# Host-packed weight pieces, x loads spread over the opening, and the sample tiles' pooling set-up moved between engines in an eight-core encoder trunk

## The chip, the cores and the metric

The kernel is one program that runs on all 8 cores of one Trainium2 chip. The cores don't talk to each other: each takes 2,048 rows of the prompt (with 32 rows ahead of them) and 4 of the 32 sample streams of 64 rows. The metric is the device time of the slowest core in microseconds (us), as the median over runs. Engines are named as in the profile: PE (matmul), DVE (VectorE), ACT (ScalarE), POOL (GpSimd), SP (the queue that issues most DMAs); ACT issues the loads of x.

## The reference, cut to what matters

```python
def pool_mixer(h, hist, pos0, w_pool, pool_scale):
    u = concatenate([hist, h], axis=1)            # hist: 15 stored rows of each sample stream
    # trailing means over windows 2, 4, 8, 16 of u, one window per group of 256 channels, minus the token
    d = ...
    out = einsum('blgc,gcd->blgd', d, w_pool)     # four 256 x 256 products
    return out * pool_scale, u[:, N - 15:]        # and the last 15 rows of u as the new state

# layer 0
x = x + pool_mixer(rmsnorm(x, norm_mix[0]), ...)
x = x + sqrelu_mlp(rmsnorm(x, norm_mlp[0]), w_up[0], w_down[0])    # (relu(h @ w_up))**2 @ w_down, 4096 wide
# layer 1
x = x + conv_mixer(rmsnorm(x, norm_mix[1]), ...)                   # 3072-wide projection, depthwise conv, 1024 x 1024
x = x + sqrelu_mlp(rmsnorm(x, norm_mlp[1]), w_up[1], w_down[1])
y = rmsnorm(x, norm_final)
```

## The kernel before, in words

x stays in SBUF for the whole run as tiles of 128 rows: tiles 0 to 15 are prompt, 16 and 17 are samples, and tile 18 (`HALO`) is 32 rows ahead of the prompt, of which 2 are carried on. The MLP and conv weights are streamed once. They are cut into 20 chunks (`CHUNKS`) of 8 pieces; a piece is 128 x 1024 floats (512 KB), loaded by SP into a staging buffer and cast by POOL to bf16 into one of two weight buffers `W` (L941, L944, L950). The first eight pieces are staged in X tiles 8 to 15, which are still free.

The order of all work is one list, `seq`, written by `plan()`. Every engine walks that list and does its own part of each step, in order, with semaphores between engines. The opening, in which layer 0's pooling and the first two MLP chunks overlap, goes in ticks. For tile t the steps are: `xload` (ACT issues the load), `pool_h` (ACT: squares, sum and 1/rms; DVE: the normalised tile `h0`), `pool_band` (PE: banded matmuls that form the windowed means, DVE and ACT each copy a half to `dTs`), `pool_mix` (PE: the product with the pooling weights `wp_p` or `wp_s`, DVE adds it to X in two halves), `norm` (ACT: the 1/rms of the MLP's norm, POOL: the scaled tile `hb`), `turn` (PE transposes `hb`, DVE copies it to `hT`). The four `up` steps of an iteration (PE, then ACT relu `r`, then DVE `aT`) need the `hT` of their tiles; `down` steps (PE, then DVE adds to X) follow. `ITS` is the list of iterations (chunk, group of tiles); `advance(n)` lets n of their steps into a tick, but stops at an `up` whose tiles are not turned yet. A tick has 0 such steps up to tick 2, 4 in ticks 3 to 6 and 7 from tick 7.

Sample tiles differ in three ways before the change. Their pooling weights `wp_s` are made by POOL in step `pool_samples` (L893, after which L897 casts the stored state to `hs`). Their normalised tile also goes out as new state, so DVE writes it in float32 to `h0f` (L776) and ACT casts that to `h0` (L692). And ACT issues the state's store (L697); the next tile's `h0f` waits for it.

Of the kernel before, what the change touches and what calls it, by code (L numbers as in the profile page):

```python
# [6 lines left out]
F32 = mybir.dt.float32  # L7
# [29 lines left out]
POOL_ORDER = list(range(18)) + [HALO]  # L37
# [51 lines left out]
def plan():  # L89
# [121 lines left out]
    xloads(HALO, 0, 1, 2, 3)  # L211
    seq.append(("pool_h", HALO))
    for tick in range(-2, n + 2):
        mlp = 0 if tick < 3 else 4 if tick < 7 else 7
        if tick + 2 < 18:
            seq.append(("pool_h", tick + 2))
# [8 lines left out]
        if 15 <= tick + 2 < 18:  # L225
            seq.append(("npool", tick + 2))
# [38 lines left out]
def raises(s):  # L265
# [48 lines left out]
def build_program():  # L314
# [197 lines left out]
    def program_pe(e):  # L512
# [9 lines left out]
        for i, s in enumerate(seq):  # L522
            kind = s[0]
            kp = C.before[i]["pe"]
            if kind == "pool_band":
# [6 lines left out]
                if t in (16, 17):  # L532
                    e.wait_ge(act_h0, due("h0c", ("pool_h", t)))
# [123 lines left out]
    def program_act(e):  # L657
# [15 lines left out]
        for i, s in enumerate(seq):  # L673
            kind = s[0]
            kp = C.before[i]["pe"]
            if kind == "xload":
# [4 lines left out]
                e.dma_start(out=X[0:rows, t, :], in_=xin[XROW[t]:XROW[t] + rows, :]).then_inc(in_x[t], 16)
            elif kind == "pool_h":
# [6 lines left out]
                if t in (16, 17):  # L689
# [70 lines left out]
    def program_dve(e):  # L760
        e.memset(epsb, EPS).then_inc(dve_set, 1)
        e.memset(hsf, 0.0).then_inc(dve_set, 1)
        for i, s in enumerate(seq):
            kind = s[0]
            kp = C.before[i]["pe"]
            if kind == "pool_h":
                t = s[1]
                rows = 32 if t == HALO else 128
                e.wait_ge(act_r0, C.before[i]["r0"] + 1)
                if t in (16, 17):  # L770
                    if t == 16:
                        e.wait_ge(in_gb0, 16)
                    e.wait_ge(out_npool, 16 if t == 16 else 48)
# [375 lines left out]
```

## Time and profile before

| | |
|---|---|
| median of 3 runs | 1406.08 us (1405.61 to 1407.31) |
| profiled execution, its own time | 1410.02 us |
| its span, on the slowest core | 1408.4 us (the cores: 1401.4 to 1408.4) |
| PE busy | 1340.5 us (95%) |
| DVE / ACT / POOL busy | 869.4 (62%) / 394.1 (28%) / 302.3 us (21%) |
| read from HBM | 97.04 MB, 76 GB/s over the span |

The share of PE is an average. Between 202 and 600 us it is 100%, so the questions are where the missing 5% lie and what PE waits for there. A matmul also takes longer while the granted clock is at 1.2 instead of 2.4 GHz; such time counts as busy.

### The profile page before, as it was taken

The page shows a single profiled execution, that of the slowest core. Times are in us where ns is not written, and L with a number is a line of the kernel's source. Part 1 is how long each engine was busy: PE and PEld are TensorE (multiplying, and loading weights), DVE is VectorE, ACT ScalarE, POOL GpSimd, SP SyncE. Part 2 cuts the span into 40 slices and gives each one's busy share as a digit, 9 for nine tenths or more (in the row PEclk, how much of TensorE's full clock was granted, in tenths as well). Part 3 has the DMA queues.
Part 4 walks back from the last instruction along what each step waited for, and adds up shares of the span by engine and source line. Part 5 has one row for each costly group of instructions (what it writes and reads, how often), then busy time and mean ns, then how long its engine had stood idle before and what let it go on. Part 6 is the DMA issues. An engine that isn't in the chain of part 4 may idle for free.

```text
span 1408.4 us, 24614 instructions; the slowest of 8 cores (1401.4 to 1408.4 us)
## 1 busy us (share of the span) xinstructions
PE 1340.5 (95%) x7344; PEld 683.2 (49%) x7344; DVE 869.4 (62%) x1414; ACT 394.1 (28%) x883; POOL 302.3 (21%) x377
## 2 busy tenths in 40 slices
PE   2699789999999999999999999999999999999997
PEld 2556545444444444454545444544444444444464
DVE  3567655555555555567777777755555555555576
ACT  4555421111111111454222224611111111111155
POOL 1621014020202012334223013512011020201023
PEclk9899999999999999999999999999999999999999
DMA  8450005230304031212222111113031130302024
GB/s 276 161 192 2 10 1 179 61 97 24 120 1 120 17 104 45 77 31 76 76 76 77 44 61 61 62 60 120 18 103 61 61 104 17 120 2 90 1 106 165
DMA packets 48444, 108.40 MB, mean 77 GB/s; under 512 B 3849, under 2 KB 17417, under 8 KB 48322
## 3 DMA queue, kind: packets, MB, share of 16 engines
q1 hardware_dynamic: 45532, 96.96, 21.6%
q10 hardware_dynamic: 2790, 9.88, 2.0%
q8 instruction: 69, 1.13, 0.3%
q14 instruction: 53, 0.43, 0.1%
HBM read 97.04 MB, written 9.79 MB: 76 GB/s over the span
## 4 chain that ended last, share of the span: by engine, by line
PE 89%; DVE 3%; ACT 3%; issue 2%; DMA 2%; POOL 1%; ACTq 0%; DVEq 0%; SPq 0%; POOLq 0%
PE ps L611 35%; PE ps L599 35%; PE ps L625 12%; PE ps L636 4%; ACT junk L663 2%; DMA psbb<-psb 2%; PE ps L587 1%; PE ps L574 1%; DVE X L832 1%; POOL hb L905 1%; POOL W L941 0%; ACT sd L666 0%; POOL hT L893 0%; DMA stage<-w_up 0%; DVE hT L815 0%
## 5 line engine op out<-in xcount | busy, mean ns | idle before, releaser
L611 PE MATMUL ps<-W,aT 128*128 128x512 bf16 x2368 | 572.2, 380 | 0.6 <-DVE aT L825 0.5
L599 PE MATMUL ps<-hT,W 128*128 128x512 bf16 (+2 forms) x2816 | 562.1, 342 | 8.9 <-DVE hT L815 8.7
L832 DVE TENSOR_TENSOR X<-ps,X 128x512 f32<-128x512 f32 (+1 forms) x736 | 480.1, 682 | 12.6 <-PE ps L611 12.2
L825 DVE TENSOR_TENSOR aT<-ps,r 128x512 bf16<-128x512 f32 (+2 forms) x352 | 209.0, 594 | 407.9 <-ACT r L717 403.8
L717 ACT ACTIVATE r<-ps 128x512 f32<-128x512 f32 (+2 forms) x352 | 182.3, 520 | 781.2 <-PE ps L599 750.0
L599 PEld LDWEIGHTS ps<-hT,W 128*128 128x128 bf16 x2816 | 274.1, 98 | 259.9 <-issue 16.1
L611 PEld LDWEIGHTS ps<-W,aT 128*128 128x128 bf16 x2368 | 228.1, 97 | 255.7 <-issue 7.7
L625 PE MATMUL ps<-hT,W 128*128 128x512 bf16 (+2 forms) x960 | 195.1, 359 | 2.4 <-DVE gT L862 2.4
L941 POOL TENSOR_SCALAR W<-stage,gcolsb 128x512 bf16<-128x512 f32 x120 | 82.2, 701 | 507.7 <-PE ps L599 419.4
L625 PEld LDWEIGHTS ps<-hT,W 128*128 128x128 bf16 x960 | 93.0, 97 | 99.1 <-issue 6.4
L905 POOL TENSOR_SCALAR hb<-X,rs 128x1024 bf16<-128x1024 f32 (+1 forms) x56 | 62.8, 1121 | 241.5 <-ACT rs L670 222.5
L663 ACT ACTIVATE junk<-X 128x1024 bf16<-128x1024 f32 (+2 forms) x93 | 97.4, 1047 | 22.5 <-DVE X L811 9.1
L944 POOL TENSOR_SCALAR W<-stage 128x1024 bf16<-128x1024 f32 x60 | 62.4, 1043 | 97.0 <-DMA stage<-w_down 48.7
L950 POOL TENSOR_SCALAR W<-stage,gcolsb 128x256 bf16<-128x256 f32 x96 | 49.2, 531 | 118.8 <-PE ps L625 58.1
L636 PE MATMUL ps<-W,gT 128*128 128x512 bf16 x288 | 70.8, 379 | 0.0
L587 PE MATMUL ps<-identb,hb 128*128 128x128 bf16 (+1 forms) x448 | 34.4, 220 | 22.6 <-POOL hb L905 20.9
L854 DVE SCALAR_TENSOR_TENSOR yb<-u,cwb,yb 128x512 f32<-128x512 f32 (+1 forms) x40 | 29.3, 734 | 37.8 <-ACT yb L743 37.8
L743 ACT ACTIVATE yb<-u,cwb 128x512 f32<-128x512 f32 (+1 forms) x40 | 27.2, 679 | 82.8 <-DVE u L849 82.8
L587 PEld LDWEIGHTS ps<-identb,hb 128*128 128x128 bf16 (+1 forms) x448 | 28.8, 99 | 37.6 <-issue 29.2
L636 PEld LDWEIGHTS ps<-W,gT 128*128 128x128 bf16 x288 | 27.2, 97 | 29.6 <-issue 2.1
L815 DVE COPY hT<-ps 128x1024 bf16<-128x1024 bf16 (+1 forms) x56 | 37.1, 663 | 6.5 <-PE ps L587 6.5
L849 DVE TENSOR_TENSOR u<-ps,v_sb 128x512 f32<-128x512 f32 (+1 forms) x40 | 25.3, 633 | 14.5 <-PE ps L625 7.9
(59 smaller groups left out, 395.1 us busy)
## 6 DMA issues: line engine op xcount, KB each, us to landing
stage<-w_up SPq DMA_DIRECT2D x60, 512.0 KB, 4.1
stage<-w_down SPq DMA_DIRECT2D x60, 512.0 KB, 4.1
stage<-w_cin SPq DMA_DIRECT2D x24, 512.0 KB, 4.1
X<-xin ACTq DMA_DIRECT2D x18, 512.0 KB, 6.5
y<-yo SPq DMA_DIRECT2D x18, 512.0 KB, 2.7
stage<-w_cout SPq DMA_DIRECT2D x8, 512.0 KB, 4.0
X<-w_up SPq DMA_DIRECT2D x4, 512.0 KB, 25.0
X<-w_down SPq DMA_DIRECT2D x4, 512.0 KB, 18.6
```

The lines of the kernel that those rows point to most:

```text
L587: mm = e.transpose(out=to[:, d, 0:R], in_=hb[b][0:R, d * 128:(d + 1) * 128], identity=ident[0:R, 0:R])
L599: mm = e.matmul(bank(kp)[:, 0:n], w_up_of(ci % 2)[:, d, fb * 128:(fb + 1) * 128], hT[:, d, c0:c0 + n], start=d == 0, stop=d == 7)
L611: mm = e.matmul(bank(kp)[0:R, :], aT[it % 2][:, fb, off:off + R], w_down_of(ci % 2)[:, fb, dh * 512:(dh + 1) * 512], start=fb == 0, stop=f ...
L625: mm = e.matmul(bank(kp + x)[:, 0:n], w_cin_of(ci % 2)[:, sec, d, jj * 128:(jj + 1) * 128], hT[:, d, c0:c0 + n], start=d == 0, stop=d == 7)
L636: mm = e.matmul(bank(kp), gT[it % 2][:, jj, off:off + 128], w_cout_of(ci % 2)[:, jj, dh * 512:(dh + 1) * 512], start=jj == 0, stop=jj == 1)
L663: e.activation(out=junk[0:rows, :], in_=X[0:rows, t, :], func=AF.Square, accum_out=ss[0:rows, col:col + 1]).then_inc(act_st, 1)
L717: e.activation(out=r_sb[kr % 2][:, 0:n], in_=bank(kp)[:, 0:n], func=AF.Relu).then_inc(act_relu, 1)
L825: e.tensor_tensor(out=aT[it % 2][:, fb, 0:n], in0=bank(kp)[:, 0:n], in1=r_sb[kr % 2][:, 0:n], op=ALU.mult).then_inc(dve_ps, 1)
L832: e.tensor_tensor(out=x, in0=bank(kp)[0:R, :], in1=x, op=ALU.add).then_inc(dve_ps, 1)
L905: e.tensor_scalar(out=hb[b][0:R, :], in0=X[0:R, t, :], scalar1=rs[0:R, col:col + 1], scalar2=1.0, op0=ALU.mult, op1=ALU.mult).then_inc(poo ...
L941: op = e.tensor_scalar(out=w_up_of(ci % 2)[:, 2 * piece + a, :], in0=st[:, a * 512:(a + 1) * 512], scalar1=gcols[:, c:c + 1], scalar2=1.0, ...
L944: op = e.tensor_scalar(out=w_down_of(ci % 2)[:, piece - 4, :], in0=st, scalar1=1.0, scalar2=1.0, op0=ALU.mult, op1=ALU.mult)
```

## The change

Four edits go together. The host packs every weight piece as one contiguous 128 x 1024 block (`wst`) and the pooling weights with each partition's 8 KB in a row. ACT issues the loads of x tiles 2 to 7 one or two to a tick instead of five tiles up front, and each after the statistics of an earlier tile. `wp_s` is made by DVE right after the first `pool_mix`, and the stored state has a step of its own (`pool_state`) on POOL, one tick earlier. For sample tiles DVE writes the bf16 `h0` directly; `h0f` for the new state is a separate DVE product in a step `npool`, and SP issues its store. With that `HALO` moves from the end of the pooling order to after tile 7, and the iteration of chunk 1 on tiles 8 to 11 changes places with that of chunk 0 on tiles 14 and 15.

```diff
-POOL_ORDER = list(range(18)) + [HALO]
+POOL_ORDER = list(range(8)) + [HALO] + list(range(8, 18))
...
-    its = [(0, p[0]), (0, p[1]), (0, p[2]), (1, 0), (0, p[3]), (0, p[4]), (1, 1), (0, p[5]), (0, p[6]), (0, p[7]),
-           (1, 2), (0, s), (1, 3), (1, s)]
+    its = [(0, p[0]), (0, p[1]), (0, p[2]), (1, 0), (0, p[3]), (0, p[4]), (1, 1), (0, p[5]), (0, p[6]), (1, 2),
+           (0, p[7]), (0, s), (1, 3), (1, s)]
...
-    xloads(HALO, 0, 1, 2, 3)
+    xloads(HALO, 0, 1)
     seq.append(("pool_h", HALO))
...
+        if -2 <= tick < 3:
+            xloads(*[[2, 3], [4], [5], [6], [7]][tick + 2])
...
-        if 15 <= tick + 2 < 18:
-            seq.append(("npool", tick + 2))
+        if tick == 0:
+            seq.append(("pool_weights_s",))
...
+        if 0 <= tick + 1 < n and POOL_ORDER[tick + 1] in (15, 16, 17):
+            seq.append(("npool", POOL_ORDER[tick + 1]))
+        if 1 <= tick < 4:
+            pieces(0, *[[0, 1], [2, 3, 4], [5, 6, 7]][tick - 1])
+        if tick == 3:
+            seq.append(("pool_state",))
...
-                if t in (16, 17):
-                    e.wait_ge(pe_ps, due("pe", ("pool_band", t - 3), 2))
-                    e.wait_ge(dve_h0, due("h0", s))
-                    e.copy(out=h0_of(t), in_=h0f).then_inc(act_h0, 1)
...
-                    e.wait_ge(out_npool, 16 if t == 16 else 48)
-                    if t == 17:
-                        e.wait_ge(act_h0, 1)
-                    e.scalar_tensor_tensor(out=h0f, in0=X[:, t, :], scalar=rs[:, t:t + 1], in1=gb0,
+                    e.wait_ge(in_gb0, 16)
+                    e.scalar_tensor_tensor(out=h0_of(t), in0=X[:, t, :], scalar=rs[:, t:t + 1], in1=gb0,
...
+            elif kind == "pool_weights_s":
+                for g in range(4):
+                    for cb in range(2):
+                        op = e.tensor_tensor(out=wp_s[:, g, cb, :], in0=wpf[:, 2 * g + cb, :],
+                                             in1=psb[:, g * 256:(g + 1) * 256], op=ALU.mult)
+                op.then_inc(dve_wp, 1)
...
-        e.dma_start(out=wpf, in_=w_pool.rearrange("g (c p) d -> p (g c) d", p=128)).then_inc(in_wpool, 16)
+        e.dma_start(out=wpf, in_=w_pool).then_inc(in_wpool, 16)
...
+                e.dma_start(out=staged(k), in_=wst[k]).then_inc(in_first[k] if k < 8 else in_stage[k % 2], 16)
```

How this moves instructions shows in the order of each engine. First DVE in the opening, from the pooling weights of the prompt on (`h_2_69` is the normalised tile 2, the X rows are the additions of `pool_mix`, hT is where `wp_s` lives). Before:

```order
L793 SCALAR_TENSOR_TENSOR wp_p<-wpf,gcolsb,psbb 128x256 x8
L781 TENSOR_SCALAR h_2_69<-X,rs 128x1024
L803 CAST dTs_75<-ps 128x512
L811 TENSOR_TENSOR X<-ps,X 128x512 x2
L781 TENSOR_SCALAR h_3_70<-X,rs 128x1024
L803 CAST dTs_74<-ps 128x512
L811 TENSOR_TENSOR X<-ps,X 128x512 x2
```

And of the change:

```order
L791 SCALAR_TENSOR_TENSOR wp_p<-wpf,gcolsb,psbb 128x256 x8
L769 TENSOR_SCALAR h_2_69<-X,rs 128x1024
L801 CAST dTs_75<-ps 128x512
L811 TENSOR_TENSOR X<-ps,X 128x512 x2
L782 TENSOR_TENSOR hT<-wpf,psbb 128x256 x8
L769 TENSOR_SCALAR h_3_70<-X,rs 128x1024
L801 CAST dTs_74<-ps 128x512
```

Eight products now stand between the additions for tile 0 and those for tile 1. On POOL the same part begins with the casts of pieces (W rows, two to a piece) before:

```order
L941 TENSOR_SCALAR W_45<-X,gcolsb 128x512 x2
L905 TENSOR_SCALAR hb_53<-X,rs 128x1024
L941 TENSOR_SCALAR W_45<-X,gcolsb 128x512 x4
L905 TENSOR_SCALAR hb_54<-X,rs 128x1024
L941 TENSOR_SCALAR W_45<-X,gcolsb 128x512 x2
```

And of the change:

```order
L899 TENSOR_SCALAR hb_53<-X,rs 128x1024
L933 TENSOR_SCALAR W_45<-X,gcolsb 128x512 x4
L899 TENSOR_SCALAR hb_54<-X,rs 128x1024
L933 TENSOR_SCALAR W_45<-X,gcolsb 128x512 x4
L936 TENSOR_SCALAR W_45<-X 128x1024
```

Piece 0 moved behind the first `hb`, and four casts instead of two stand between the second `hb` and the end of the `up` pieces. Second, PE around the transposes of tiles 8 and 9 (identb rows), behind which the `up` steps of tiles 8 and 9 stand. Before, from the `pool_mix` that comes ahead of the transpose of tile 9:

```order
L574 MATMUL ps<-wp_p,dTs_74 128x256 x8
L611 MATMUL ps<-W_46,aT_50 128x512 x4
L599 MATMUL ps<-hT,W_45 128x256 x8
L611 MATMUL ps<-W_46,aT_50 128x512 x4
L587 MATMUL ps<-identb,hb_53 128x128 x8
L611 MATMUL ps<-W_46,aT_50 128x512 x4
L599 MATMUL ps<-hT,W_45 128x256 x8
```

And of the change, from the `pool_mix` ahead of the transpose of tile 8 to that of tile 9:

```order
L598 MATMUL ps<-hT,W_45 128x256 x8
L610 MATMUL ps<-W_46,aT_50 128x512 x4
L586 MATMUL ps<-identb,hb_53 128x128 x8
L610 MATMUL ps<-W_46,aT_50 128x512 x4
...
L573 MATMUL ps<-wp_p,dTs_75 128x256 x8
L586 MATMUL ps<-identb,hb_54 128x128 x8
L598 MATMUL ps<-hT,W_45 128x256 x8
```

The tick of tile 9's transpose has no `up` and no `down` ahead of it any more, only the sixteen banded matmuls (left out at the dots) and one `pool_mix`. Third, ACT at the first sample tile (r rows are relus). Before:

```order
L663 ACTIVATE junk,ss<-X 128x1024
L666 ACTIVATE sd<-ss,epsb 128x1
L670 ACTIVATE rs<-sd 128x1
L692 CAST h_0_67<-h0f 128x1024
L663 ACTIVATE junk,ss<-X 128x1024
L666 ACTIVATE sd<-ss,epsb 128x1
L670 ACTIVATE rs<-sd 128x1
L704 CAST dTs_75<-ps 128x512
L717 ACTIVATE r_51<-ps 128x256
L697 DMA npool<-h0f 15x1024 x2
```

And of the change:

```order
L662 ACTIVATE junk,ss<-X 128x1024
L665 ACTIVATE sd<-ss,epsb 128x1
L669 ACTIVATE rs<-sd 128x1
L662 ACTIVATE junk,ss<-X 128x1024
L665 ACTIVATE sd<-ss,epsb 128x1
L669 ACTIVATE rs<-sd 128x1
L696 CAST dTs_75<-ps 128x512
L709 ACTIVATE r_51<-ps 128x256
```

The cast from `h0f` and the stores are gone from ACT; the statistics of tile 16 and those of the MLP's norm stand back to back.

## Rows read from the trace of the kernel before

**Rows 1.** Windows: stretch, its length, busy us of each engine, PEclk, DMA share, GB/s.

```profile
0.00:28.00 28.00, 4.14 (x33) 2.81 (x34) 7.60 (x15) 10.50 (x24) 0.20 (x4) 1.00 0.87 264
28.00:82.00 54.00, 38.42 (x326) 28.59 (x325) 30.64 (x50) 27.36 (x69) 30.90 (x38) 0.81 0.64 209
82.00:139.00 57.00, 55.55 (x439) 34.84 (x437) 41.56 (x71) 29.22 (x71) 8.34 (x8) 1.00 0.17 62
139.00:202.00 63.00, 50.80 (x364) 31.18 (x363) 37.52 (x65) 24.12 (x58) 7.92 (x7) 0.93 0.03 6
202.00:600.00 398.00, 398.00 (x1980) 188.82 (x1979) 225.32 (x365) 77.16 (x149) 76.33 (x104) 1.00 0.25 75
```

**Rows 2.** The chain of work that ended last, opening: start, us, what.

```profile
2.45 21.60 DMA psbb<-psb
24.63 2.86 DVE wp_p L793 x7
27.84 1.88 PE ps L574 x8
...
39.91 1.87 PE ps L599 x8
```

**Rows 3.** DMA queues from 8 to 14 us: packets, MB, share of time.

```profile
q10 hardware_dynamic: 351, 1.31, 62.8%
q1 hardware_dynamic: 520, 0.55, 36.2%
```

**Rows 4.** Loads by line: SP's fourth piece, then the last two of the state.

```profile
L983 SPq DMA_DIRECT2D X<-w_up x1: 1343/1343/1343, 12.4 to 12.4; - x1
DMA to landing us min/median/max: 23.8/23.8/23.8
...
L969 SPq DMA_DIRECT2D hsf<-spool x2: 496/679/862, 28.8 to 29.7; - x2
DMA to landing us min/median/max: 10.7/12.6/14.4
```

**Rows 5.** Timeline of DVE, ACT and POOL in the opening.

```profile
30.42 0.74 DVE L781 TENSOR_SCALAR h<-X,rs 128x1024 bf16<-128x1024 f32 x1
32.59 0.69 DVE L811 TENSOR_TENSOR X<-ps,X 128x512 f32<-128x512 f32 x1 [0.16 <-PE ps L574]
39.47 1.32 DVE L781 TENSOR_SCALAR h<-X,rs 128x1024 bf16<-128x1024 f32 x1
...
34.58 1.04 ACT L663 ACTIVATE junk<-X 128x1024 bf16<-128x1024 f32 x1
...
36.79 1.11 POOL L905 TENSOR_SCALAR hb<-X,rs 128x1024 bf16<-128x1024 f32 x1
50.58 1.12 POOL L905 TENSOR_SCALAR hb<-X,rs 128x1024 bf16<-128x1024 f32 x1 [5.78 <-ACT rs L670]
62.46 1.12 POOL L905 TENSOR_SCALAR hb<-X,rs 128x1024 bf16<-128x1024 f32 x1 [1.32 <-ACT rs L670]
```

**Rows 6.** The page's costliest groups, casts of an `up` piece.

```profile
L941 POOL TENSOR_SCALAR W<-stage,gcolsb 128x512 bf16<-128x512 f32 x120 | 82.2, 701 | 507.7 <-PE ps L599 419.4
```

**Rows 7.** Waits of PE, 28 to 82 us: total, times, longest.

```profile
PE ps L587 <- POOL hb L905: 12.6, 5, 3.9
```

**Rows 8.** Waits of PE, 139 to 202 us.

```profile
PE ps L587 <- POOL hb L905: 6.0, 3, 3.1
PE ps L599 <- DVE hT L815: 4.5, 3, 2.7
```

**Rows 9.** Timeline of ACT, DVE and PE at the first sample tile.

```profile
147.30 1.04 ACT L692 CAST h<-h0f 128x1024 bf16<-128x1024 f32 x1 [3.35 <-DVE h0f L776]
...
145.94 1.27 DVE L776 SCALAR_TENSOR_TENSOR h0f<-X,rs,gb0b 128x1024 f32<-128x1024 f32 x1
...
155.78 1.80 PE L599 MATMUL ps<-hT,W 128*128 128x256 bf16 x8 [2.69 <-DVE hT L815]
160.05 1.04 PE L599 MATMUL ps<-hT,W 128*128 128x256 bf16 x8
```

More of the change, by code:

```diff
@@ L214, in plan @@
         mlp = 0 if tick < 3 else 4 if tick < 7 else 7
-        if tick + 2 < 18:
-            seq.append(("pool_h", tick + 2))
+        if tick + 2 < n and POOL_ORDER[tick + 2] != HALO:
+            seq.append(("pool_h", POOL_ORDER[tick + 2]))
+        if -2 <= tick < 3:
+            xloads(*[[2, 3], [4], [5], [6], [7]][tick + 2])
         normed(tick - 1)
@@ L271, in raises @@
         r["r0"] = 1
-        r["h0"] = 2 if s[1] == 15 else 1
-        r["h0c"] = 1 if s[1] in (16, 17) else 0
+        r["h0"] = 1
+    elif kind == "npool":
+        r["np"] = 1
     elif kind == "norm":
@@ L807, in program_dve @@
                 R = ROWS[t]
+                if t in (15, 16, 17):
+                    e.wait_ge(dve_np, due("np", ("npool", t)))
                 for dh in range(2):
@@ L888, in program_pool @@
             kind = s[0]
-            if kind == "pool_samples":
-                e.wait_ge(in_wpool, 32)
-                for g in range(4):
-                    for cb in range(2):
-                        op = e.tensor_tensor(out=wp_s[:, g, cb, :], in0=wpf[:, 2 * g + cb, :],
-                                             in1=psb[:, g * 256:(g + 1) * 256], op=ALU.mult)
-                op.then_inc(pool_wp, 1)
+            if kind == "pool_state":
                 e.wait_ge(in_spool, 64)
@@ L965, in program_sp @@
             kind = s[0]
-            if kind == "pool_samples":
+            if kind == "pool_state":
                 e.wait_ge(dve_set, 2)
@@ L974, in program_sp @@
             elif kind == "piece":
-                ci, piece = s[1:]
-                what, l, q = CHUNKS[ci]
                 k = C.before[i]["w"]
-                st = staged(k)
-                landed = in_first[k] if k < 8 else in_stage[k % 2]
                 if k >= 10:
                     e.wait_ge(pool_w, k - 1)
-                if what == "mlp" and piece < 4:
-                    e.dma_start(out=st.rearrange("p (a f) -> p a f", a=2),
-                                in_=w_up[l, 2 * piece * 128:(2 * piece + 2) * 128, q * 512:(q + 1) * 512]
-                                .rearrange("(a p) f -> p a f", p=128)).then_inc(landed, 16)
-                elif what == "mlp":
-                    r0 = q * 512 + (piece - 4) * 128
-                    e.dma_start(out=st, in_=w_down[l, r0:r0 + 128, :]).then_inc(landed, 16)
-                elif piece < 6:
-                    sec, half = piece // 2, piece % 2
-                    c0 = sec * 1024 + q * 256
-                    e.dma_start(out=st.rearrange("p (a f) -> p a f", a=4),
-                                in_=w_cin[4 * half * 128:(4 * half + 4) * 128, c0:c0 + 256]
-                                .rearrange("(a p) f -> p a f", p=128)).then_inc(landed, 16)
-                else:
-                    r0 = q * 256 + (piece - 6) * 128
-                    e.dma_start(out=st, in_=w_cout[r0:r0 + 128, :]).then_inc(landed, 16)
+                e.dma_start(out=staged(k), in_=wst[k]).then_inc(in_first[k] if k < 8 else in_stage[k % 2], 16)
+            elif kind == "npool":
+                t = s[1]
+                e.wait_ge(dve_np, due("np", s))
+                for o, r0 in {15: [(0, 113)], 16: [(1, 49), (2, 113)], 17: [(3, 49), (4, 113)]}[t]:
+                    e.dma_start(out=npool_d[o, :, :], in_=h0f[r0:r0 + 15, :]).then_inc(out_npool, 16)
             elif kind == "conv_state_in":
@@ L1039, in build_program, with _pieces @@
     return nc
+def _pieces(w_up, w_down, w_cin, w_cout):
+    out = []
+    for kind, l, q in CHUNKS:
+        if kind == "mlp":
+            up = w_up[l, :, q * 512:(q + 1) * 512].reshape(4, 2, 128, 512)
+            out += [up[k].transpose(1, 0, 2).reshape(128, 1024) for k in range(4)]
+            out += [w_down[l, q * 512 + k * 128:q * 512 + (k + 1) * 128, :] for k in range(4)]
+        else:
+            cin = w_cin.reshape(2, 4, 128, 3, 4, 256)
+            for sec in range(3):
+                out += [cin[half, :, :, sec, q].transpose(1, 0, 2).reshape(128, 1024) for half in range(2)]
+            out += [w_cout[q * 256 + k * 128:q * 256 + (k + 1) * 128, :] for k in range(2)]
+    return np.stack(out)
 def _bands(core):
```

68 lines of the change are left out of this document (26 added, 42 removed).

## The prediction

> **What bounds the kernel now.** I read the windows first, since the share of PE is an average. They show PE busy for all 398 us from 202 to 600 us; no edit of this change touches what limits that stretch, which is the matmuls themselves. What is open lies before it: PE stands idle 28.0 - 4.1 = 23.9 us up to 28 us, 54.0 - 38.4 = 15.6 us from 28 to 82 us, 1.5 us from 82 to 139 us, and 63.0 - 50.8 = 12.2 us from 139 to 202 us [rows 1]. Since PE is full afterwards, every microsecond by which the `up` of the sample tiles at about 200 us comes sooner is a microsecond of the end. The question is one of three places, and each has its own view.
>
> The opening: the chain starts with one DMA, the broadcast pool scale `psb`, asked for at 2.45 us and landed 21.6 us later, at 24.05. Then DVE makes `wp_p` until 27.5 and PE does the first `pool_mix`; the first `up` starts at 39.91 us [rows 2]. The DMA queues say why it takes so long: between 8 and 14 us ACT's queue (q10) moved 1.31 MB and SP's (q1) 0.55 MB, in 351 and 520 packets [rows 3]. ACT's x tiles go in packets of 3.7 KB on average, SP's, the pooling weights ahead of `psb`, in packets of 1.1 KB, and SP gets 30% of the bytes.
>
> The end of the opening: the list of waits from 139 to 202 us has 6.0 us in three waits for POOL's `hb` and 4.5 us in three for DVE's `hT` [rows 8]. The timeline shows where they begin: ACT stands 3.35 us before its cast of `h0f`, which waits for DVE [rows 9], and the MLP norm of tile 13 stands behind that cast on ACT.
>
> **The opening, worked out.** Ahead of `psb` and with it SP asks for 162 + 16 + 1024 + 512 KB = 1.76 MB, the same as before. The change gives the pooling weights long rows, and ACT asks for 1.18 MB first, the next tiles one by one. With packets of equal size SP should get half of the 0.31 MB/us that [rows 3] show, 0.155 instead of 0.092. The 1.05 MB of pooling weights then take 6.8 instead of 11.4 us: `psb` lands 4.6 us sooner, at about 19.4 us. Bounds: no gain, if the sharing doesn't go by packets; and if ACT's later tiles took nothing, 2.94 MB at 0.31 MB/us from 2.5 us is 12.0 us, a gain of 12. I take 4.6, since the x tiles 2 and 3 are asked for at about 9 us and compete from then on.
>
> The Trainium skill (DMA: Bandwidth & Descriptors, Specifications) says that transfers reach line rate from 512 B on. By this the old 1.1 KB packets were long enough, and the packing would buy no rate; the rows of the two queues show their shares and don't decide it. With it the gain in this term would be nothing; that is a rival below.
>
> After `psb` the path is longer than before. DVE makes `wp_s` right behind the additions for tile 0: eight products at 2.86 / 7 = 0.41 us [rows 2], 3.3 us. Everything DVE does for tile 1 comes after. Before, the addition for tile 1 ended at 33.28 and ACT came to tile 1's norm at 34.58, so 1.3 us of slack cover a part [rows 5]: 2.0 us remain. What waits behind it is ACT's norm of tile 1, then POOL's `hb`, the transpose and the first `up`. On POOL four casts instead of two stand between this `hb` (36.79 to 37.90) and the first `up` at 39.91: four casts of 0.70 us [rows 6] are 2.8 us against the 2.0 us that the transpose and copy take, 0.8 us more. Sum: the first `up` moves by -4.6 + 2.0 + 0.8 = **-1.8 us**, to 38.1. The fourth piece landed at 12.4 + 23.8 = 36.2 us [rows 4]; with two casts after it (1.4 us) that allows an `up` at 37.6 even if it lands no sooner, so it is nearly the next bound, but not above it. The bounds of the term are +2.8 (nothing gained at `psb`) and -9.2, cut to about -6 by the piece, if that comes 4 us sooner.
>
> One edit could cost more: while POOL works, DVE is slower, 1.32 us for an `h0` at 39.47 against 0.74 at 30.42 [rows 5]. The Trainium skill (SBUF — State Buffer, SBUF: two separate sides) says why: a DVE operation with two SBUF inputs and a POOL operation hold a shared port pair one at a time, and the other waits. The new `wp_s` products have two SBUF inputs, and `hb` of tile 0 (1.1 us) falls beside them. By the rule 1.1 us would be added to the sum; I leave them out.
>
> Taking `wp_s` from POOL (later in the opening) I cost at nothing: after it, `hb` still waited 1.32 us for ACT's statistics at 62.46 [rows 5], so POOL was not what ended last. The 15.6 us of idle from 28 to 82 us stay, because the loop ACT, POOL, PE, DVE in ticks with few steps is not touched. In the chunks after 202 us PE is full, so contiguous pieces give nothing there. The `npool` stores stand on SP ahead of the pieces of chunk 2, which are then asked for at about 180 instead of 84 us, still before 202, when they can first be cast: nothing.
>
> **The middle.** `HALO` goes after tile 7, so tiles 8 and 9 come a tick later, and in the tick of tile 9's transpose `advance` finds no step: PE has two `down` halves, a transpose, the banded product and one `pool_mix` after the last `up`, some 3.9 us. The way round is longer: from the start of one set of statistics on ACT (34.58) to the start of its `hb` on POOL (36.79) it is 2.2 us [rows 5], with the set of the next `pool_h` ahead of it about 4.0, then `hb` 1.1, and some 0.5 for the relu and the hand-overs, 5.6 us. So PE waits 1.7 us for `hb`, and then about 0.9 us for `hT` (the two shorter of the three such waits in [rows 8] make 4.5 - 2.7 = 1.8 us). A tick without steps cost up to 3.9 us in the wait for `hb` [rows 7]. With 1.4 us for a slower clock after it (below) I take 4.0 us, less the 1.1 us by which the old place before tile 8 and 9's `up` was idle already (the 1.5 us of this stretch [rows 1]): **+2.9 us**. Bounds: 0 and +6.
>
> **The sample tiles.** Between 139 and 202 us 12.2 us are idle, and after the long waits matmuls ran at 1.2 GHz: eight of an `up` took 1.80 us at 155.78 and 1.04 at 160.05 [rows 9]. A mean granted clock of 0.93 over 63 us [rows 1] is 8.8 us at the lower level, in which 4.4 us of full-speed work are lost; together 16.6 us. In the change ACT's cast of 1.04 us and its wait of 3.35 are gone, twice, so the waits for `hb` close (6.0, and the 1.4 behind them). `HALO` is no longer last. The 512-wide `up` steps of tiles 8 to 11 lie in the ticks of tiles 15 to 17, each with twice the work of a 256-wide one, which is more than a tick's loop leaves open. What stays: the `hT` of tile 13 stands directly before its `up` and behind DVE's additions, as before; I keep its 2.7 us. And the one before the sample tiles' own `up`, 0.9 us. With 1.8 us for the lower clock this is 5.4 us: **-11.2 us**. DVE gets the two `h0f` products on top (1.27 us each [rows 9]), on an engine busy for 37.5 of 63 us [rows 1]; they delay additions, not `up` steps that are ready. Bounds: -5 (only the waits for `hb` go) and -15.
>
> **Sum.** -1.8 + 2.9 - 11.2 = -10.1 us. On the profiled execution's own 1410.0 us this is 1399.9; that execution lies 3.9 us above the median of the runs, 1406.1, so the forecast is **1396 us**.
>
> **The rivals.** (1) *The load of `psb` doesn't come sooner.* The queues may share by something other than packets. Against it: 520 and 351 packets in the same 6 us. Then the first `up` comes 2.8 us later than before, and the time is 1406.1 + 2.8 + 2.9 - 11.2 = 1400.6 us. This is also where the skill's 512 B rule leads. (2) *More closes than I count.* The stall in the middle is covered and `psb` lands at 16: -5 + 1 - 13, 1389 us. (3) *The sample tiles gain nothing, as DVE takes ACT's place.* DVE has five products where it had three, and its additions free the banks of PE. For it: the 4.5 us for `hT` [rows 8]. Then -1.8 + 2.9 and about -2: 1405 us, within 0.2%. (4) *Slower: the stored state holds POOL.* Step `pool_state` now stands on POOL ahead of the `hb` of tile 3 (before at 50.58 [rows 5]), and waits for four loads of 60 KB that SP asks for behind all eight pieces. They landed by 29.7 + 14.4 = 44.1 us [rows 4]; the `hb` is wanted from about 1.8 us sooner than then, 48.8. Each microsecond later is one on the path; the whole is slower by over 0.2% (2.8 us) only past 48.8 + 10.1 + 2.8 = 61.7 us. With 66 us the time is 1396 + 17 = 1413. Against it: the load is on a queue whose bytes don't grow.
>
> **How the numbers follow.** The forecast has 0.55, rival 1 0.20, rival 2 0.11, rival 3 0.09, rival 4 0.05. Faster by over 0.2% (2.8 us, about what a measurement of this kernel can tell) holds the first three and a bit of the fourth case: 0.88. Within 0.2%: 0.07. Slower: 0.05. The range reaches from rival 2 to just past rival 1: 1389 to 1402 us, leaving out some 2 in 10.
>
> **What would show it.** The landing of `psb` at 17 to 21 us instead of 24.05; the first `up` at 36 to 40; a new wait of PE for `hb` and `hT` before the `up` of tiles 8 and 9, 2.5 us together; idle time of PE in the 63 us before the sample tiles' `up` down from 12.2 to about 4 us; that `up` at about 189 instead of 199 us. I am wrong if PE has idle time after this point that it did not have, if waits for `hT` behind DVE's new products exceed 5 us, or if the first `up` is not before 41.

## The result and the profile after

The changed kernel takes 1391.61 us (median; 1390.98 to 1392.21) beside 1406.69 us of the kernel before on the same chip: a ratio of 0.9892, 95% interval 0.9875 to 0.9910, 15.1 us less. The forecast of 1396 was 4.4 us too high; the range held it. In some executions of the experiments below one die had a lower granted clock; the times given are of the others, and where such a run went into a ratio (a3_wps_pool, o1_best, o3_best_five, o4_best_four) its interval is wide and its time in the table too high.

The windows of the profiled execution (core 6, span 1390.5 us), with the columns of [rows 1]:

```profile
0.00:28.00 28.00, 8.84 (x69) 6.25 (x69) 14.36 (x30) 14.60 (x33) 2.81 (x6) 1.00 0.90 285
28.00:82.00 54.00, 43.26 (x368) 30.04 (x366) 32.80 (x57) 27.61 (x69) 28.05 (x32) 0.84 0.73 223
82.00:139.00 57.00, 53.78 (x441) 34.45 (x440) 41.31 (x72) 29.05 (x72) 7.21 (x6) 0.97 0.06 20
139.00:202.00 63.00, 58.68 (x385) 35.12 (x383) 43.97 (x71) 21.15 (x51) 12.28 (x13) 0.97 0.18 48
202.00:600.00 398.00, 398.00 (x2002) 189.01 (x2000) 226.96 (x367) 84.85 (x168) 77.41 (x101) 1.00 0.24 72
```

PE gained 4.7 us up to 28 us, 4.8 to 82 and 7.9 in the last stretch before 202, and lost 1.8 in the middle. Behind 202 it is full, as before. These are the slowest cores of the two executions, and they account for themselves: 15.6 us more of busy time before 202, and 2.4 us of full-speed work that the clock gives back (worked out below), make 18.0 us; the spans differ by 17.9.

The DMA queues from 8 to 14 us answer to [rows 3]:

```profile
q1 hardware_dynamic: 415, 1.35, 70.8%
q10 hardware_dynamic: 125, 0.45, 26.4%
```

SP's queue now gets 75% of the bytes, not 30%. Of the page's DMA issues, the two in front (KB each, us to landing):

```profile
wpf<-w_pool SPq DMA_DIRECT2D x1, 1024.0 KB, 10.5
psbb<-psb SPq DMA_DIRECT2D x1, 512.0 KB, 12.9
```

`psb`, issued at 2.46, lands at 15.4; in [rows 2] that was 24.05. Core 7 of [rows 2] was one of the later ones: over the cores `psb` landed at 21.2 to 25.3 us before (median 23.0) and at 14.3 to 15.4 now (median 15.1). It no longer stands in the chain. There the second x load does, and behind it POOL:

```profile
8.90 8.73 DMA X<-xin
...
20.61 1.88 PE ps L573 x8
...
27.51 2.89 POOL W L933 x4
...
31.71 2.71 POOL W L933 x4
...
34.65 1.44 PE ps L598 x6
```

The first `up` starts at 34.65 us instead of 39.91. DVE and POOL beside each other at tile 0 (timeline of both: start, us), and the `hb` after that:

```profile
23.20 2.77 DVE L782 TENSOR_TENSOR hT<-wpf,psbb 128x256 bf16<-128x256 f32 x8
...
25.39 2.13 POOL L899 TENSOR_SCALAR hb<-X,rs 128x1024 bf16<-128x1024 f32 x1 [24.70 <-ACT rs L669]
30.61 1.12 POOL L899 TENSOR_SCALAR hb<-X,rs 128x1024 bf16<-128x1024 f32 x1
```

The first `hb`, which begins while the new `wp_s` products run, takes 2.13 us in place of 1.12. The waits of PE from 28 to 82 us ([rows 7]) and from 139 to 202 us ([rows 8]), and its timeline at the three places that the prediction names:

```profile
PE ps L586 <- POOL hb L899: 7.5, 4, 3.9
...
PE ps L598 <- DVE hT L815: 4.2, 2, 2.9
```

```profile
105.57 0.61 PE L586 MATMUL ps<-identb,hb 128*128 128x128 bf16 x8 [1.76 <-DVE X L811]
107.33 1.74 PE L598 MATMUL ps<-hT,W 128*128 128x256 bf16 x8 [1.15 <-DVE hT L815]
147.64 1.11 PE L598 MATMUL ps<-hT,W 128*128 128x256 bf16 x8 [2.90 <-DVE hT L815]
184.94 1.04 PE L598 MATMUL ps<-hT,W 128*128 128x258 bf16 x8 [1.31 <-DVE hT L815]
```

The stall at tiles 8 and 9 is there, 1.76 + 1.15 us. The view names DVE's addition for the first of them; POOL's `hb` (104.20 to 105.32 us) ended only 0.2 us before that addition:

```profile
104.20 1.12 POOL L899 TENSOR_SCALAR hb<-X,rs 128x1024 bf16<-128x1024 f32 x1 [5.91 <-ACT rs L669]
```

The waits for `hb` of the sample tiles' ticks are gone; two waits for `hT` stay. Of the signs that the prediction gave, `psb` (15.4 for 17 to 21) and the first `up` (34.65 for 36 to 40) came earlier than stated. PE's idle time in the last 63 us is 4.3 us for about 4, and the sample tiles' `up` starts at 184.94 us for about 189.

To compare all kernels, these are medians over the cores: the first `up`, PE's waits of 0.3 us or more from there to the `up` of tiles 8 and 9 (stretch A), and from there to the sample tiles' `up` (stretch B). The wait for `hT` directly before the `up` of tiles 8 and 9 is in neither; it is 1.15 us before and after the change and 1.86 in b2 and o2. The time is the ratio's, on 1406.7 us. a4, b1 and b2 have the opening of the change, and their first `up` lies 0.3 to 0.5 us before its 34.7, so smaller differences in that column say nothing.

| kernel | first up | A | B | ratio, 95% interval | time |
|---|---|---|---|---|---|
| before | 39.1 | 10.7 | 12.5 | 1 | 1406.7 |
| after | 34.7 | 10.7 | 4.2 | 0.9892 [0.9875, 0.9910] | 1391.6 |
| a1_pack_only | 32.1 | 10.8 | 12.8 | 0.9953 [0.9939, 0.9967] | 1400.1 |
| a2_x_upfront | 34.1 | 9.2 | 4.2 | 0.9884 [0.9866, 0.9902] | 1390.4 |
| a3_wps_pool | 33.9 | 12.0 | 4.2 | 0.9912 [0.9868, 0.9955] | 1394.3 |
| a4_old_order | 34.3 | 10.3 | 8.0 | 0.9930 [0.9914, 0.9946] | 1396.9 |
| b1_h0f_cast | 34.4 | 9.9 | 5.5 | 0.9911 [0.9897, 0.9925] | 1394.2 |
| b2_six_steps | 34.2 | 10.0 | 1.7 | 0.9848 [0.9834, 0.9862] | 1385.3 |
| b3_wps_late | 34.1 | 10.6 | 4.2 | 0.9896 [0.9882, 0.9910] | 1392.1 |
| o1_best | 32.1 | 10.8 | 4.2 | 0.9878 [0.9855, 0.9902] | 1389.5 |
| c1_before_six | 38.5 | 11.1 | 8.5 | 0.9970 [0.9959, 0.9982] | 1402.5 |
| o2_best_six | 32.2 | 9.3 | 1.7 | 0.9830 [0.9817, 0.9843] | 1382.8 |
| o3_best_five | 32.5 | 9.7 | 0.7 | 0.9849 [0.9801, 0.9898] | 1385.5 |
| o4_best_four | 32.1 | 14.6 | 0 | 0.9850 [0.9823, 0.9877] | 1385.6 |

### The profile page after: what moved, and what is told of

Its sections match the earlier page's. It is cut to its first block, busy times and chain, and to the rows that moved or that the text cites. A ratio compares the mean times of both kernels' runs of the same rounds, so it can differ in the third digit from the quotient of the medians.

```text
span 1390.5 us, 24611 instructions; the slowest of 8 cores (1384.4 to 1390.5 us)
## 1 busy us (share of the span) xinstructions
PE 1337.8 (96%) x7344; PEld 682.0 (49%) x7344; DVE 873.9 (63%) x1424; ACT 392.2 (28%) x881; POOL 299.9 (22%) x369
## 4 chain that ended last, share of the span: by engine, by line
PE 92%; ACT 2%; DVE 2%; issue 1%; DMA 1%; POOL 1%; ACTq 0%; DVEq 0%; POOLq 0%
PE ps L610 36%; PE ps L598 36%; PE ps L624 12%; PE ps L635 4%; PE ps L586 2%; ACT junk L662 1%; DMA X<-xin 1%; PE ps L573 1%; POOL hb L899 0%; DVE X L832 0%; POOL W L933 0%; ACT sd L665 0%; DVE hT L815 0%; PE ps L552 0%; DVE yb L854 0%
## 5 line engine op out<-in xcount | busy, mean ns | idle before, releaser
L662 ACT ACTIVATE junk<-X 128x1024 bf16<-128x1024 f32 (+2 forms) x93 | 97.4, 1047 | 15.1 <-DMA X<-xin 7.9
L586 PE MATMUL ps<-identb,hb 128*128 128x128 bf16 (+1 forms) x448 | 34.4, 220 | 14.7 <-POOL hb L899 12.4
L849 DVE TENSOR_TENSOR u<-ps,v_sb 128x512 f32<-128x512 f32 (+1 forms) x40 | 25.3, 633 | 14.8 <-PE ps L624 10.0
## 6 DMA issues: line engine op xcount, KB each, us to landing
wpf<-w_pool SPq DMA_DIRECT2D x1, 1024.0 KB, 10.5
```

The lines of the kernel that those rows point to most:

```text
L586: mm = e.transpose(out=to[:, d, 0:R], in_=hb[b][0:R, d * 128:(d + 1) * 128], identity=ident[0:R, 0:R])
L662: e.activation(out=junk[0:rows, :], in_=X[0:rows, t, :], func=AF.Square, accum_out=ss[0:rows, col:col + 1]).then_inc(act_st, 1)
```

## The experiments

**a1: only the packing.** The kernel before, with the host's layout of the weight pieces and the pooling weights and SP's two kinds of load as in the change.

```diff
-        e.dma_start(out=wpf, in_=w_pool.rearrange("g (c p) d -> p (g c) d", p=128)).then_inc(in_wpool, 16)
+        e.dma_start(out=wpf, in_=w_pool).then_inc(in_wpool, 16)
...
+                e.dma_start(out=st, in_=wst[k]).then_inc(landed, 16)
```

> The kernel before with one part of the change: weight pieces and pooling weights packed by the host. Theory A (packing lets SP's queue take a larger share against ACT's x tiles): psb lands at 16 to 19 us instead of 21 to 25, the first up comes some 4 us sooner, and the time is 1402 to 1403 us against 1406.7. Rival B (only the later requests for x do it): psb lands as before, 1406 to 1407 us. Nothing after the first up should change under either.

Measured: 1398.6 to 1400.4 us. Its chain and its queues from 8 to 14 us, with x asked for up front as before (core 7):

```profile
2.44 13.42 DMA psbb<-psb
...
32.55 1.03 PE ps L596 x8
```

```profile
q1 hardware_dynamic: 196, 1.04, 53.2%
q10 hardware_dynamic: 197, 0.74, 43.4%
```

The packing alone brings `psb` from 24.05 to 15.9 us and the first `up` from 39.1 to 32.1. It is the whole gain of the opening and more: the other edits give some 2.6 us of it back. A and B are those of before, so nearly all of it comes through, 6.6 us. Rival B is out; theory A had the landing right and the gain too small by some 2 us.

**a2: x up front.** The changed kernel with its x loads asked for as before.

```diff
-    xloads(HALO, 0, 1)
+    xloads(HALO, 0, 1, 2, 3)
...
-        if -2 <= tick < 3:
-            xloads(*[[2, 3], [4], [5], [6], [7]][tick + 2])
...
+        if -2 <= tick < 2:
+            xloads(tick + 6)
```

> The changed kernel with x tiles 2 and 3 asked for up front again and 4 to 7 at the end of a tick as before. Theory A: packed pieces keep most of the gain, psb at 17 to 19 us, first up at 35 to 36 us instead of 34.7, 1391.5 to 1393 us. Rival B: the requests for x were the cause, psb at 21 us or later, first up at 38, 1395 us or more.

Measured: 1387.8, 1389.8 and 1392.5 us, `psb` at about 15.8 (median over the cores, 15.1 in the change) and the first `up` at 34.1. Rival B is out. Spreading the x loads brings nothing that can be measured; the intervals overlap.

**a3: `wp_s` on POOL again**, in the new step `pool_state`.

```diff
-        if tick == 0:
-            seq.append(("pool_weights_s",))
...
             if kind == "pool_state":
+                e.wait_ge(dve_wp, 1)
+                for g in range(4):
+                    for cb in range(2):
+                        op = e.tensor_tensor(out=wp_s[:, g, cb, :], in0=wpf[:, 2 * g + cb, :],
+                                             in1=psb[:, g * 256:(g + 1) * 256], op=ALU.mult)
```

> The changed kernel with wp_s made by POOL in the pool_state step instead of by DVE in the opening. Theory C (the products on DVE cost the opening 2.0 us for DVE's queue and 1.0 us for the first hb, which took 2.13 instead of 1.12 us beside them; POOL has slack later): first up at 32 to 33 us, 1389 to 1390 us. Rival D (POOL's 5.5 us there were what held the ticks from 52 to 75 us): first up sooner all the same, but the waits for hb in those ticks grow by 2 to 4 us, and the time is 1392 to 1394 us.

Measured: 1390.2 to 1393.4 us, median 1391.8, the time of the change. First `up` 0.8 us sooner, and then PE waits longer for tile 3's `hb` (timelines of POOL and PE, core 0):

```profile
39.14 5.98 POOL L885 TENSOR_TENSOR hT<-wpf,psbb 128x256 bf16<-128x256 f32 x8
45.07 1.03 POOL L889 CAST hs<-X 128x1024 bf16<-128x1024 f32 x1
46.09 1.12 POOL L897 TENSOR_SCALAR hb<-X,rs 128x1024 bf16<-128x1024 f32 x1
...
47.45 1.01 PE L584 MATMUL ps<-identb,hb 128*128 128x128 bf16 x8 [4.76 <-POOL hb L897]
```

The same eight products take 5.98 us on POOL and 2.77 on DVE, and on POOL they end shortly before `hb`, with only the cast of the stored state between. What the first `up` gains is lost again in A (12.0 for 10.7). That is rival D's mechanism at about half its size; theory C's gain did not come.

**a4: the old order.** `HALO` last, and the old places of the two iterations.

```diff
-POOL_ORDER = list(range(8)) + [HALO] + list(range(8, 18))
+POOL_ORDER = list(range(18)) + [HALO]
...
-    its = [..., (0, p[5]), (0, p[6]), (1, 2),
-           (0, p[7]), (0, s), (1, 3), (1, s)]
+    its = [..., (0, p[5]), (0, p[6]), (0, p[7]),
+           (1, 2), (0, s), (1, 3), (1, s)]
```

> The changed kernel with HALO at the end of the pooling order and the old order of iterations. Theory E (the order carries a third of the gain: an early tick without statistics of a new tile, 1.7 us, and the last two waits, 3.7 us and their slower clock, less the new stall of 1.8 us at tile 9): 1395 to 1398 us. Rival F (the separate state product carries the end by itself, the order only trades one stall for another): 1391 to 1393 us.

Measured: 1395.1 to 1399.4 us. Its waits from 139 to 202 us (core 0):

```profile
PE ps L586 <- POOL hb L899: 3.1, 1, 3.1
PE ps L598 <- DVE hT L815: 3.1, 3, 1.3
PE ps L586 <- DVE X L811: 1.9, 1, 1.9
```

Without the cast B is 8.0, with cast and stores (a1) 12.8; with the new order it is 4.2. So some 4.8 us of waits went with the sample tiles' own product and 3.8 with the order, as theory E has it. The split depends on which comes first (b1). The one wait of 3.1 us for `hb` is `HALO`'s.

**b1: cast and stores on ACT again**, in the new order.

```diff
-                    e.scalar_tensor_tensor(out=h0_of(t), in0=X[:, t, :], scalar=rs[:, t:t + 1], in1=gb0,
+                    e.scalar_tensor_tensor(out=h0f, in0=X[:, t, :], scalar=rs[:, t:t + 1], in1=gb0,
...
+                    e.copy(out=h0_of(t), in_=h0f).then_inc(act_h0, 1)
```

> The changed kernel with one part undone: the full-precision h0 of the sample tiles is again made first, cast to bf16 by ScalarE, and stored from ScalarE's queue, while order, packing, pooling weights and stored state stay as changed. Question: of the idle time between the up of tiles 8/9 and that of the sample tiles (12.5 us before, 4.2 after, 8.0 with the old order), what did the new product for tiles 16 and 17 save? Theory A (a tick of a sample tile is late because its h0 passes DVE, ScalarE's cast of 0.9 us and two waits for stores, as rows 9 show): idle there 7 to 9 us, the sample up 3 to 4.5 us later, time 1394.5 to 1396. Rival B (these ticks have slack in the new order, HALO's tick having been taken out of the row behind them, and the 4 us come from the order alone, which leaves nothing for the cast): idle 4.2 to 5, time 1391 to 1392.5. The opening is the same in both: first up at 34.3.

Measured: 1393.68 us. Its waits from 139 to 202 us (core 0):

```profile
PE ps L599 <- DVE hT L823: 3.2, 2, 1.9
PE ps L587 <- POOL hb L907: 2.7, 2, 2.3
```

Between the two theories: 2.1 us by the medians, 1.3 in B, and the intervals of the ratios just overlap. One wait for `hb` of 2.3 us comes back, and the 2.9 us for `hT` become 1.9. The direct product is worth about half of what A gave it once the order is changed. Taken this way round, the order closes 7.3 us of B (12.8 in a1 to 5.5) and the product 1.3.

**b2: six steps per tick** in ticks 7 to 12, for seven.

```diff
-        mlp = 0 if tick < 3 else 4 if tick < 7 else 7
+        mlp = 0 if tick < 3 else 4 if tick < 7 else 6 if tick < 13 else 7
```

> The changed kernel with one number changed: six steps of the first chunk's work are laid between the steps of the pooling in each tick from tick 7 to tick 12, instead of seven. PE then comes to the up of tiles 8 and 9 with more pooling ticks behind it, so the two hidden states that it waited for (1.76 us for hb's X and 1.15 us for hT) are ready. Theory A (the stall is a matter of place: the up stood one tick too early): these two waits fall from 2.9 us to under 0.6, nothing new opens, time 1388.5 to 1390. Rival B (what bounds these ticks is the work of a tick on ScalarE, POOL and DVE, at about 7.5 us a tick; less matmul work in a tick only moves the idle time into the ticks): waits between first up and the up of tiles 8/9 stay at 10 to 12 us in sum, and the waits before the up of tiles 12/13 stay, time 1391 to 1393.

Measured: 1384.81 us, better than A gave. Windows (core 2):

```profile
82.00:139.00 57.00, 54.57 (x451) 34.97 (x449) 43.56 (x76) 32.51 (x81) 8.92 (x7) 1.00 0.06 20
139.00:202.00 63.00, 61.27 (x407) 36.08 (x406) 45.23 (x76) 19.11 (x45) 13.08 (x15) 1.00 0.22 63
```

The two waits at tiles 8 and 9 (2.9 us) became one of 1.86 for `hT`, not the 0.6 of theory A; the one of 2.90 before the `up` of tiles 12 and 13 became 1.3, that of the sample tiles 0.44. And the granted clock is 1.00 from 82 to 202 us, on all eight cores, where the change has 0.97 on most: 6% of 120 us less at 1.2 GHz, which is some 3.6 us of full-speed work. That is more than half of the gain.

**b3: `wp_s` on DVE, but in tick 3.**

```diff
-        if tick == 0:
-            seq.append(("pool_weights_s",))
...
         if tick == 3:
             seq.append(("pool_state",))
+            seq.append(("pool_weights_s",))
```

> The changed kernel with the eight products of the sample tiles' pooling weights still on VectorE, but in tick 3, beside the copy of the stored state, instead of tick 0, in front of the first weight casts. Theory A (they lie on the path to the first up: they hold VectorE 2.8 us, and beside them GpSimd's first hb took 2.13 us in place of 1.12): hb of tile 0 back to 1.1 us, first up 1.0 to 2.5 us sooner (32 to 33.5 for 34.6), nothing lost in tick 3 more than 1 us, time 1389.5 to 1390.5. Rival B (the first up is bound by the weight pieces, which land and are cast at their own pace: piece 8 is cast at 32 to 33 us whatever stands ahead): first up moves by under 0.5 us, and in tick 3 the 2.8 us on VectorE delay a hidden state that PE waits for: time 1391.5 to 1393.

Measured: 1391.86 us, the time of rival B. `hb` of tile 0 is short again, as theory A has it (timeline of POOL, core 3), but the first `up` is only 0.6 us sooner:

```profile
25.52 1.12 POOL L898 TENSOR_SCALAR hb<-X,rs 128x1024 bf16<-128x1024 f32 x1 [24.83 <-ACT rs L668]
26.61 3.12 POOL L932 TENSOR_SCALAR W<-X,gcolsb 128x512 bf16<-128x512 f32 x4
29.84 1.12 POOL L898 TENSOR_SCALAR hb<-X,rs 128x1024 bf16<-128x1024 f32 x1
```

**c1: the kernel before with six steps** in ticks 7 to 12 (the edit of b2).

> The kernel before with one number changed: six steps of the first chunk's work per tick from tick 7 to 12 instead of seven. Question: is part of what the change's new order gains only the spreading of the same work over more ticks, which this number does too? Theory A (the waits of the sample tiles' ticks come from there being too little work left for them, so any postponing helps): idle between the up of tiles 8/9 and the sample up falls from 12.5 to 7 to 9 us, time 1400 to 1403. Rival B (the waits for hb there come from the cast and the stores on ScalarE, as the prediction has it for two of them, whatever work is left): idle 11.5 to 12.5 us, time 1405.5 to 1407.

Measured: 1401.5 to 1404.2 us, ratio 0.9970 [0.9959, 0.9982]. The waits from 110 us to the sample tiles' `up` are 8.5 us in sum, as A has it (core 7):

```profile
PE ps L587 <- POOL hb L905: 6.7, 3, 3.1
PE ps L599 <- DVE hT L815: 1.3, 2, 0.7
PE ps L587 <- DVE aT L825: 0.5, 1, 0.5
```

But only those for `hT` close; those for `hb` stay at 6.7 us, as B says. They need the edits to the sample tiles' path and the order.

**o1: a combination.** x up front, `wp_s` in tick 3, `pool_state` in tick 4, and the pieces from tick 0.

```diff
-        if 1 <= tick < 4:
-            pieces(0, *[[0, 1], [2, 3, 4], [5, 6, 7]][tick - 1])
+        if 0 <= tick < 4:
+            pieces(0, *[[0], [1, 2], [3, 4], [5, 6, 7]][tick])
```

> A version put together from what the first four runs showed: the changed kernel, with x asked for up front as before (staggering gave nothing), the first chunk's weight pieces asked for and cast from tick 0 on, as before (with the packing alone, first up came at 32.1 that way), the sample tiles' pooling weights on VectorE in tick 3, and the copy of the stored state in tick 4. The order of PE's work is that of the changed kernel. Theory A (the opening's gain of the packing and the sample tiles' gain of the reordering add up): first up at 32 to 32.5, waits up to the up of tiles 8/9 10 to 11 us, waits from there to the sample up about 4.2 us, time 1388.5 to 1389.5. Rival B (what starts sooner waits longer, because hb of tiles 1 to 3 still stands behind the same eight casts on GpSimd and the middle ticks are bound by their own chain): first up at 32 to 33, but waits up to 8/9 of 12 to 13 us, time 1391 to 1392.

Measured: 1386.8, 1387.0, 1387.0 and 1389.2 us. First `up` at 32.1 with A at 10.8 and B at 4.2: the two gains add. Against b3 and a2 (34.1 each) the place of the pieces is worth 1.4 to 2.0 us, as each of these two was 0.6 us before the change.

**o2, o3, o4: this with six, five and four steps** in ticks 7 to 12.

> Two versions in one: the earlier weight pieces and later pooling weights (first up at 32.05 where the changed kernel has 34.7) with six steps per tick in ticks 7 to 12 (waits between the up of tiles 8/9 and the sample up of 1.7 us where the changed kernel has 4.2). Theory A (both gains lie in different stretches and add): first up at 32, waits up to 8/9 10 to 11 us, then 1.7, time 1382 to 1383. Rival B (the early start is waited away, since the ticks around 45 to 75 us are bound by the chain of ScalarE and GpSimd): waits up to 8/9 at 12 us or more, time 1384.5 to 1385.5.

> As the version with six steps per tick, but with five. Theory A (six was not yet the least that covers a tick's chain; the hT wait of 1.86 us at the up of tiles 8/9 goes too, and more work is left for the last ticks): time 1380 to 1382. Rival B (with five steps, some 5 us of matmul work beside 2 us of pooling work, a tick is shorter on PE than its chain on ScalarE, GpSimd and VectorE, and each of the six ticks waits 0.5 to 1 us for hb): waits between first up and 8/9 up 12 us or more, time 1384 to 1388.

> As the version with five steps per tick in ticks 7 to 12, but with four, the number that ticks 3 to 6 have. With five, PE waited 0.74 us once between 72 us and 202 us and was busy in all of the 63 us from 139 to 202, so there is nothing left to win behind 82 us but that one wait. Theory A (a tick's own chain on ScalarE, GpSimd and VectorE is the floor: about 5.6 us by the prediction's rows, against 2 us of pooling work and four steps of 0.85 to 1.7 us each on PE): the ticks with 256-wide steps wait for hb or hT again, 0.5 to 1.5 us each, waits between 82 and 139 us of 3 to 6 us, time 1382 to 1385, against 1379.6 with five. Rival B (the chain has slack at four as well, only ticks 3 to 6 wait because the eight casts stand in them): no new wait over 0.5 us, time 1379 to 1380.5.

Measured: o2 1382.8 to 1383.5 us in five runs, theory A. o3 1379.4 and 1379.8 us, theory A and better (ratio 0.9849 [0.9801, 0.9898]). o4 1384.3, 1384.4 and 1387.9 us, theory A (0.9850 [0.9823, 0.9877]). The last two stretches of o3 (core 0) and the waits from 72 to 139 us of o3 and o4 (core 0) show the turning point:

```profile
82.00:139.00 57.00, 56.26 (x473) 36.94 (x472) 46.85 (x79) 34.83 (x87) 9.02 (x8) 1.00 0.05 19
139.00:202.00 63.00, 63.00 (x401) 36.59 (x400) 44.63 (x76) 16.02 (x37) 15.33 (x18) 1.00 0.28 82
```

```profile
PE ps L586 <- DVE X L811: 0.7, 1, 0.7
```

```profile
PE ps L586 <- POOL hb L899: 4.4, 4, 1.3
```

With five, PE is busy in all 63 us. With four, PE waits for `hb` in four ticks, which fits a chain of ACT and POOL that is longer than PE's work of a tick. o3 is the fastest version, 12 us under the change, but that stands on two runs.

## Why the prediction was right, and where it wasn't

The sum had -1.8 (opening), +2.9 (middle) and -11.2 (sample tiles). By the table, the first `up` moved by -4.4 us, waits in A by 0.0, waits in B by -8.3. The clock adds: by the prediction's own reckoning, 0.81 to 0.84 over 54 us gives back 1.6 us of full-speed work, 1.00 to 0.97 over 57 us costs 1.7, 0.93 to 0.97 over 63 us gives 2.5. Together -4.4 + 0.0 - 8.3 - 2.4 = -15.1 us, which is the measured difference. That it fits to the tenth is luck: the waits are medians over the cores, the clock is that of the slowest ones. By the medians of the eight cores' clocks (0.855 to 0.87, 1.00 to 0.97, 0.94 to 0.97) it gives back 1.0 us, and 1.4 of the 15.1 us are assigned to nothing. The forecast's sum, -10.1 us, was short by 5.0: 2.6 us in the opening, 1.2 in the middle, where an earlier wait closed, and 1.6 of clock up to 82 us, which it kept as it was, less 0.4 that the sample tiles didn't give.

**"`psb` lands 4.6 us sooner, at about 19.4 us"** was mis-sized: 8.7 us sooner. The pooling weights ahead of it took 10.5 us to landing, where they had 14.8, which is 4.3 us and what the step worked out. It left out that `psb` itself, behind them on the same queue, took 7.2 us more in the kernel before (1.99 + 14.8 = 16.8 to 24.05) and 2.9 in the change (12.5 to 15.4). Two loads in a row were cheaper, and only one was counted. Why `psb` itself came faster, with the same bytes in the same layout, stays open. From 17 to 24 us SP's queue moved 1.29 MB in the kernel before, over twice what `psb` has, so loads behind it moved beside it; no run packs the pooling weights alone. The weights' row of the kernel before, from its DMA issues:

```profile
wpf<-w_pool SPq DMA_DIRECT2D x1, 1024.0 KB, 14.8
```

That the queues share by packets is open: 196 to 197 packets in a1 fit, 520 to 351 in [rows 3] don't.

**The rule of 512 B** (the Trainium skill, DMA: Bandwidth & Descriptors, Specifications), which led to rival 1, speaks of rate, and in rate the trace shows no gain: from 8 to 14 us the two queues together moved 1.86 MB in [rows 3] and 1.78 MB in a1. What changed is SP's share of it, 0.55 MB before and 1.04 in a1, beside the same x loads, and the share is what `psb` waits for: the 1 MB ahead of it took 15.0 us and then 10.4 (medians over the cores). So it was wrong to infer from the rule that nothing would be gained. Rival 1 is out.

**"2.0 us remain" for `wp_s` and "0.8 us more" for the casts** had the two the wrong way round. b3 moves `wp_s` away for 0.6 us, o1 moves the pieces for 1.4 to 2.0. In the chain POOL stands with four casts between the two `hb` and four behind, 5.6 us; DVE's products lie beside it.

**"I leave them out"**, the 1.1 us of the shared port, was the wrong choice, though it cost little. `hb` of tile 0 begins at 25.5 us in the change and in b3 (medians over the cores). It took 1.5 to 2.1 us beside the products (median 1.76) and 1.12 without them. These 0.6 us are all that b3's first `up` gains, so nothing is left for the 2.0 us of DVE's queue. The Trainium skill (SBUF — State Buffer, SBUF: two separate sides) has the rule for a DVE operation with two SBUF inputs, and the direction agrees. The amount is not explained by it alone: on core 6 the products end at 25.97 us, 0.6 us into this `hb`, which became 1.0 us longer. And the `h0` of [rows 5] that the prediction puts under this rule has one SBUF input.

**"The 15.6 us of idle from 28 to 82 us stay"** failed; it was 10.7. The earlier first `up` explains a part. The rest is the ticks. The transpose of tile 5 and the `up` behind it waited 1.77 and 1.34 us before, 0.34 and 1.15 in the change:

```profile
72.72 0.61 PE L587 MATMUL ps<-identb,hb 128*128 128x128 bf16 x8 [1.77 <-POOL hb L905]
74.67 1.86 PE L599 MATMUL ps<-hT,W 128*128 128x256 bf16 x8 [1.34 <-DVE hT L815]
...
63.47 0.61 PE L586 MATMUL ps<-identb,hb 128*128 128x128 bf16 x8 [0.34 <-DVE aT L825]
65.23 1.03 PE L598 MATMUL ps<-hT,W 128*128 128x256 bf16 x8 [1.15 <-DVE hT L815]
```

This is `HALO`'s tick: it has no `pool_h` ahead, so ACT has one set of statistics fewer there. a4, with `HALO` last, has 2.06 and 1.34 us there again (1.9 us more than the change, on every core). This is what hid the new stall: A stayed at 10.7 us with 1.76 us more in it. The tick before, tile 4's, fell too, from 3.31 (at 63.83 us) to 1.34 on the cores shown, but not by the order: a4 has 1.46 there, and ACT took 2.14 us on that core of the kernel before to issue the two x loads ahead, 0.82 in the change.

**The middle.** "1.7 us for `hb`, and then about 0.9 us for `hT`" is 1.76 and 1.15, with 1.7 us of clock behind it for 1.4. Less the 1.15 us that stood there before, this is +3.5 us for +2.9. The mechanism was right and the size nearly; DVE's addition ended as late as `hb`, which the prediction did not have.

**The sample tiles.** "-11.2 us" is -10.8 with the slowest cores' clock: 4.2 us of waits and 1.9 of clock stay, where 3.6 and 1.8 were kept. The 2.7 us for tile 13's `hT` are 2.90. But the cause was given too much to ACT's cast: with the new order the cast and its stores are worth some 2 us (b1), and without it 4.8 us of B (a1 to a4).

**Rivals.** Of rival 2 the half on `psb` came true (15.4 us), not the covered stall. Rival 3 asked for waits on DVE's products, and B fell to 4.2. Rival 4: the stored state was cast from 39.93 us on and waited for nothing.

## What to carry to other kernels

Count every load on a queue down to the one that is waited for: here the second one gained as much as the one whose layout was changed. When work is spread by a table of steps per tick, try the table along with the engines' parts. One number there (seven to six) was worth 6.3 us on the change and seven to five some 7.4 on the combined version, more than the new order here (5.3 us, a4); on the kernel before, seven to six was worth 4.2 us (c1). Too few costs it again, at four.

## What the runs showed of the hardware

- Packet size against the neighbour queue: with packets of 1.1 KB SP's queue moved 0.55 MB in 6 us beside 1.31 MB of ACT's; with 5.3 KB (1.04 MB in 196 packets) 1.04 beside 0.74. The sum of the two hardly changed, 1.86 and 1.78 MB.
- SP's own time to issue fell as well: four `up` pieces with short rows took it 10.21 us, eight packed ones 9.89 us in a1, beside the same x loads. In the change, with fewer x loads beside them, the eight took 7.93 us:

```profile
3.41 7.93 SPq L970 DMA_DIRECT2D X<-wst x8
```

- A product of two SBUF operands of 128x256 (float32 in, bf16 out) takes 0.35 us on DVE (2.77 / 8) and 0.75 on POOL (5.98 / 8).
- Where short waits closed, the clock rose with them: from seven steps to six, B fell by 2.5 us (4.2 to 1.7), and the granted clock from 82 to 202 us was 1.00 instead of 0.97, worth another 3.6 us.
